# Two alternating attention accumulators, three dense banks, and compressed units placed inside selected units

**Profiler page.** The page is one execution under the profiler, slowest core; times in us unless marked ns, Lnnn a source line. Parts: engine busy times, 40 slices in busy tenths (PEclk is TensorE's granted clock), DMA queues, the critical chain, the costliest instruction groups (busy, mean ns, idle before and its releaser), DMA issues.

```text
span 1213.3 us, 28263 instructions; the slowest of 8 cores (1209.6 to 1213.3 us)
## 1 busy us (share of the span) xinstructions
PE 1106.0 (91%) x9695; PEld 647.5 (53%) x9864; DVE 555.0 (46%) x1196; ACT 746.5 (62%) x1336; POOL 320.8 (26%) x349
## 2 busy tenths in 40 slices
PE   2698999999899999999899998989999899999995
PEld 1346665665665665566556554655554344444442
DVE  3533644544455454455453546555442233433344
ACT  4753677888776888777788865778771113333432
POOL 4211143151360612174414046260407000000000
PEclk9899999999999999999999999999999999999997
DMA  9985500006220300460040009221019941241224
GB/s 235 185 85 54 58 8 20 14 14 61 38 33 25 41 20 6 50 74 9 20 49 12 11 19 135 37 34 30 10 60 203 187 99 35 70 131 43 70 70 156
DMA packets 117782, 76.18 MB, mean 63 GB/s; under 512 B 63117, under 2 KB 110989, under 8 KB 117645
## 3 DMA queue, kind: packets, MB, share of 16 engines
q0 software_dynamic: 88656, 27.42, 23.4%
q1 hardware_dynamic: 28989, 46.95, 13.0%
HBM read 84.98 MB, written 16.78 MB: 84 GB/s over the span
## 4 chain that ended last, share of the span: by engine, by line
PE 75%; issue 7%; ACT 6%; DVE 5%; DMA 4%; POOL 2%; SPq 1%; DVEq 0%; ACTq 0%; POOLq 0%
PE psb L464 17%; PE psb L629 14%; PE psb L540 12%; PE psb L566 7%; PE psb L417 7%; PE psb L438 5%; PE psb L603 4%; DMA s_wt<-wpb 3%; PE psb L426 2%; PE psb L543 2%; PE psb L530 1%; ACT s_Pb L727 1%; ACT s_Q L672 1%; DMA s_xt<-x 1%; PE psb L560 1%
## 5 line engine op out<-in xcount | busy, mean ns | idle before, releaser
L727 ACT ACTIVATE s_Pb<-psb 128x512 bf16<-128x512 f32 (+1 forms) x864 | 489.8, 579 | 176.6 <-PE psb L543 104.2
L464 PE MATMUL psb<-s_hT,s_wc 128*128 128x512 bf16 x969 | 296.4, 380 | 19.4 <-ACT s_Q L672 4.6
L566 PEld LDWEIGHTS psb<-s_V,s_Pb 128*128 128x128 bf16 x3296 | 209.5, 98 | 147.9 <-issue 5.2
L566 PE MATMUL psb<-s_V,s_Pb 128*128 128x65 bf16 x3296 | 241.4, 193 | 11.2 <-ACT s_Pb L727 3.3
L540 PE MATMUL psb<-s_Q,s_KS 128*128 128x512 bf16 (+3 forms) x584 | 194.2, 344 | 0.0
L1036 POOL TENSOR_TENSOR s_prod<-s_O_st,s_coef 128x768 f32<-128x768 f32 x64 | 96.3, 1504 | 343.4 <-DVE s_coef L901 343.4
L417 PE MATMUL psb<-s_hT,s_wa 128*128 128x512 bf16 x480 | 138.5, 393 | 20.3 <-ACT s_hT L657 15.3
L464 PEld LDWEIGHTS psb<-s_hT,s_wc 128*128 128x128 bf16 x1024 | 92.1, 98 | 72.3 <-issue 26.4
L629 PE MATMUL psb<-s_hT,s_wt 128*128 128x512 bf16 x499 | 121.1, 383 | 5.0 <-DVE s_O_st L890 2.2
L890 DVE COPY s_O_st<-psb 128x260 f32<-128x260 f32 x128 | 54.6, 427 | 150.1 <-PE psb L566 149.9
L540 PE MATMUL psb<-s_Q,s_KW 96*128 96x512 bf16 x448 | 118.8, 302 | 2.5 <-DVE s_V L798 2.5
(11 more groups left out here) (124 smaller groups left out, 1482.8 us busy)
## 6 DMA issues: line engine op xcount, KB each, us to landing
s_xt<-x SPq DMA_DIRECT2D x16, 512.0 KB, 17.9
s_wc<-w_in POOLq DMA_DIRECT2D x32, 256.0 KB, 7.1
s_xr<-x SPq DMA_DIRECT2D x16, 512.0 KB, 5.3
out<-s_os SPq DMA_DIRECT2D x16, 512.0 KB, 3.8
s_wa<-w_in POOLq DMA_DIRECT2D x10, 512.0 KB, 6.4
scr_a<-s_oas SPq DMA_DIRECT2D x32, 128.0 KB, 1.8
scr_b<-s_obs SPq DMA_DIRECT2D x16, 256.0 KB, 2.1
s_wt<-w_in POOLq DMA_DIRECT2D x8, 512.0 KB, 21.5
```

Source lines behind the costliest of these rows:

```text
L464: mm = tensor.matmul(bank[:, :], wc[s][:, k, :], hT[:, k, tcols(j.b)], start=(k == 0), stop=(k == 7))
L566: mm = tensor.matmul(acc[:, i * 65:(i + 1) * 65], P[:, at:at + 128], V2s[s.g % 2][:, p.kt, vb, :], start=(s.first and p.off == 0 and i == ...
L727: scalar.activation(P[:, 0:s.width], bank[:, 0:s.width], AF.Exp).then_inc(s_exp, 1)
```

**Timings so far.**

- median of 3 runs: 1219.45 us (1219.24 to 1325.89)
- the profiled execution's own time: 1214.32 us
- its span on the slowest core: 1213.3 us (all cores 1209.6 to 1213.3)
- TensorE busy: 1106.0 us, 91%
- ScalarE busy: 746.5 us, 62%
- VectorE busy: 555.0 us, 46%
- granted TensorE clock, mean of the cores: 0.984 to 0.986

**Reference program.**

```python
h = rmsnorm(x, norm_w)                       # (2048, 1024) per core
proj = h @ w_in                              # 9776 columns, split
y_a = short_conv_mixer(h_a, b_a, c_a, z_a, conv_w, conv_b) @ w_proj_a
# attention: 16 heads in 4 groups that share K and V, head size 64, ALiBi
p_cmp = masked_softmax(q @ kc.T - slopes * dist_c)      # 127 compressed keys
o_cmp = p_cmp @ vc
imp = (p_cmp @ overlap).sum(over the 4 heads of a group)
top_idx = top_k(imp, 8)                      # 8 blocks of 64 keys per query
o_s = softmax over the selected blocks;  o_w = softmax over the last 512 keys
o = gates[0]*o_cmp + gates[1]*o_s + gates[2]*o_w
y_b = (o * silu(z_b)) @ w_proj_b
x = x + (sigmoid(g0)*y_a + sigmoid(g1)*y_b) @ w_out
out = rmsnorm(x, final_norm_w)
```

**Change tried.** The accumulators become two banks (psb3, psb4), and window and selected units take them alternately. A compressed unit is put inside each selected unit, after its third step (after its first where the unit has three steps), and uses the other accumulator; its head index is that of the selected unit around it. The bank that is freed goes to the dense jobs, whose ring becomes three (psb5 to psb7). Each first step carries in `before` the unit that held its accumulator last, and waits for that one's read-out: `s_ci` for a compressed unit, `s_O` for another.

```diff
-Step = namedtuple("Step", "n kind G g tg hl pieces width first last unit c w")
+Step = namedtuple("Step", "n kind G g tg hl pieces width first last c w acc before")
...
 def _plan_steps():
-    segs, n, unit, c, w = {}, 0, 0, 0, 0
-
-    def add(seg, kind, G, hl, banks):
-
-        nonlocal n, unit, c, w
+    segs, n, c, w = {}, 0, 0, 0
+    held = {}
+
+    def step(seg, kind, G, hl, rs, first, last, acc):
+
+        nonlocal n
         tg = G % 4
+        pieces, off = [], 0
+        for r in rs:
+            lo, hi = (0, 3) if kind == "c" else (max(0, r), min(3, r + 4) if kind == "w" else 3)
+            pieces.append(Piece(4 * tg + r, r, lo, hi, off))
+            off += 128 * (hi - lo + 1)
+        segs.setdefault(seg, []).append(
+            Step(n, kind, G, G // 4, tg, hl, tuple(pieces), off, first, last, c, w, acc, held.get(acc) if first else None))
+        n += 1
+        if last:
+            held[acc] = (kind, c if kind == "c" else w)
+
+    def compressed(seg, G, hl, acc):
+        nonlocal c
+        step(seg, "c", G, hl, (0,), True, True, acc)
+        c += 1
+
+    def add(seg, kind, G, hl, banks, nxt=None):
+
+        nonlocal w
+        acc = w % 2
         for pos, rs in enumerate(banks):
-            pieces, off = [], 0
-            for r in rs:
-                lo, hi = (0, 3) if kind == "c" else (max(0, r), min(3, r + 4) if kind == "w" else 3)
-                pieces.append(Piece(4 * tg + r, r, lo, hi, off))
-                off += 128 * (hi - lo + 1)
-            segs.setdefault(seg, []).append(
-                Step(n, kind, G, G // 4, tg, hl, tuple(pieces), off, pos == 0, pos == len(banks) - 1, unit, c, w))
-            n += 1
-        unit += 1
-        if kind == "c":
-            c += 1
-        else:
-            w += 1
+            step(seg, kind, G, hl, rs, pos == 0, pos == len(banks) - 1, acc)
+            if nxt is not None and pos == (0 if len(banks) == 3 else 2):
+                compressed(seg, nxt, hl, 1 - acc)
+        w += 1
     for hl in range(4):
-        add(-1, "c", 0, hl, [(0,)])
+        compressed(-1, 0, hl, hl % 2)
     for G in range(16):
         tg = G % 4
         for hl in range(4):
             add(G, "w", G, hl, [(-1,), (0,), (-4, 1), (-3, 2), (-2, 3)] if tg else [(0,), (1, 3), (2,)])
         for hl in range(4):
-            add(G, "s", G, hl, [(r,) for r in range(-4 * tg, 1)] + [(1, 3), (2,)])
-            if G < 15:
-                for nxt in ((0, 1), (2,), (3,), ())[hl]:
-                    add(G, "c", G + 1, nxt, [(0,)])
+            add(G, "s", G, hl, [(r,) for r in range(-4 * tg, 1)] + [(1, 3), (2,)], G + 1 if G < 15 else None)
     return segs
...
-            slot = 2 + k % 4 if seg < 0 else 6 + (k - n_front) % 2
+            slot = 2 + k % 4 if seg < 0 else 5 + (k - n_front) % 3
...
-            elif j.seg == 0 and pos < 2:
+            elif j.seg == 0 and pos < 3:
...
     def pe_pv(s):
         tensor.wait_ge(s_exp, s.n + 1)
-        P, acc = Pbs[s.n % 4], PS[3 + s.unit % 3]
-        if s.first and s.unit >= 3:
-            old = [o for o in STEPS if o.unit == s.unit - 3 and o.last][0]
-            if old.kind == "c":
-                tensor.wait_ge(s_ci, old.c + 1)
+        P, acc = Pbs[s.n % 4], PS[3 + s.acc]
+        if s.before:
+            kind, i = s.before
+            if kind == "c":
+                tensor.wait_ge(s_ci, i + 1)
             else:
-                tensor.wait_ge(s_O, old.w + 1)
+                tensor.wait_ge(s_O, i + 1)
         if s.kind == "c":
             m = 32 * s.tg + 31
             for i in range(4):
...
-        dense = pe_dense(DENSE, 2)
+        dense = pe_dense(DENSE, 3)
...
-        for j in DENSE[-2:]:
+        for j in DENSE[-3:]:
...
-        c, acc = s.c, PS[3 + s.unit % 3][:, 0:388].rearrange("p (i c) -> p i c", i=4)
+        c, acc = s.c, PS[3 + s.acc][:, 0:388].rearrange("p (i c) -> p i c", i=4)
...
-                           PS[3 + s.unit % 3][:, 0:260].rearrange("p (i c) -> p i c", i=4)).then_inc(s_O, 1)
+                           PS[3 + s.acc][:, 0:260].rearrange("p (i c) -> p i c", i=4)).then_inc(s_O, 1)
```

**Estimate beforehand.** The prediction took TensorE to bound the attention, with only waits able to move. From 1219.5 us it took 23 for dense waits and added 8 and 2 for accumulators: 1206 us, between 1182 and 1226.

**After the run.** Run time went down by 1.2%.

The changed kernel takes 1203.28 us (median of 4 runs, 1202.09 to 1205.44) against 1219.35 us before: a ratio of 0.9879, with a 95% interval of 0.9867 to 0.9892. That is 1.2% faster, and inside the 2% that was given 0.59. The profiled execution took 1202.09 us, with a span of 1201.0 us on the slowest core.

What follows compares the result with a forecast made beforehand.

Steps and rivals of the forecast that it cites:

- the 2% that was given 0.59: Whole kernel's time: within 2% of before, chance 0.59; faster by over 2% had 0.30, slower by over 2% 0.11.
- What bounds the kernel, and what kind of time can move: Attention: TensorE bounds it, a two-dense-part step takes 0.77 us with gapless matmuls; work stays the same, only waits move.
- The gain from the third dense bank: Dense jobs' first matmuls: most waits for the read-out two jobs before go, some hidden ones too; 23 us gained.
- The loss at the accumulators: Attention accumulators, wanted again sooner: 0.5 us for each of 16 compressed units, 8 us, plus 2 us for longer units.
- Later selection costs nothing: Selection in the attention, coming later after the change: claimed to add no time.
- The way to the slower side: Attention: VectorE's backlog holds two accumulators at nearly every unit, 47 us less the 23, ending at 1243 us.

**Why the prediction was right, and where its reasons were not.**

**What bounds the kernel, and what kind of time can move.** The prediction said that TensorE bounds the attention and that only waits can move. This held. A step of a long selected unit took 0.77 us before and 0.76 after, and the chain that ended last went from 75% to 83% TensorE.

**The gain from the third dense bank: 23 us predicted.** It was put together from visible waits of dense jobs, about 20 us, and a small allowance for those hidden in the modelled ends of matmuls. The segments whose selected units have 7, 11 or 15 steps did become 22.7 us shorter. The main cause of the outcome is this bank: with the dense jobs back on two banks and all else as changed, the kernel took 1222.33 us against 1218.82 us before the change (ratio 1.0023), where the change itself has a ratio of 0.9879. In the attention the bank is worth 789.0 - 772.0 = 17.0 us, so this term was about 6 us too large. In the long-unit segments the bank is worth 18.6 us, and in those with three-step units it cost 2.0 us. The other 4.1 us of the long-unit segments' gain come with the new place and the two accumulators: the place alone, with three accumulators and two dense banks, made the segments of 11 steps 8.2 us shorter and those of 3 and 7 steps longer, and came out even as a whole (1219.52 us, ratio 1.0004). The prediction gave the place no gain at all. The Trainium skill, page "Perfetto Trace Analysis", section "Matmuls", says that independent matmul groups should rotate through different banks, so that the read-out of one overlaps the next. Here two banks already rotated, and the third was still worth 17.0 us; the waits that two banks bring back end at read-outs by ScalarE and VectorE.

**The loss at the accumulators: 8 us predicted for short selected units, 2 us for the others.** The size came out right for the change as a whole: the four segments with three-step selected units lost 8.8 us, and in the other segments the waits for accumulators come to 2.2 us. The step of the prediction that failed is the reason given for the 8 us. It charged 0.5 us for each of 16 compressed units, because VectorE would be late to copy out a bank that is wanted one or two steps later, with two accumulators instead of three. But two accumulators instead of three, all else alike, cost these segments only 119.2 - 118.5 = 0.7 us, measured with two dense banks. Moving the compressed units alone, with three accumulators and two dense banks, had already cost them 6.1 us.

Most of the loss came from VectorE being held, not late. The compressed result goes into one of two staging buffers, and GpSimd was still reading that buffer for the segment before the one that was running. Put into the first selected unit instead of behind it, the compressed unit ended at 329.37 us, and GpSimd let go of the buffer at 333.78. VectorE stood idle for 5.68 us, and the accumulator that it could not read out stopped TensorE for 3.21 us. With a third staging buffer for these segments alone the kernel took 1197.84 us (ratio 0.9824), and the four segments fell from 121.2 back to 112.2 us, as before the change. So the staging buffer cost 9.0 us there.

What the prediction charged exists too, but is smaller. With the third staging buffer TensorE still waits six times in these segments for VectorE to read out the unit before, 4.9 us in all. The longest, 2.3 us in the thirteenth segment, has VectorE behind a dense job. The sum of 112.2 us hides this, because waits of dense jobs are gone in exchange, such as one of 3.29 us in the thirteenth segment: that segment took 31.1 us against 33.1 before the change, the fifth 27.4 against 26.2.

In the trace before, the hold by GpSimd was to be seen: the same copy waited 0.17 us for GpSimd, so it started as soon as the buffer was free, and any earlier start had to wait. The prediction did not ask what the moved read-out writes to, only what it reads.

**"Later selection costs nothing".** The prediction thought of the compressed unit that moved later. The trouble came from the first one, which moved earlier.

**The way to the slower side: VectorE's backlog holds nearly every unit, 47 us.** It did not come. The two accumulators in place of three, all else alike, cost 2.8 us of the attention. Even with the compressed units behind the selected units again, two accumulators and three dense banks took 1201.97 us (ratio 0.9854), no slower than the change. So two accumulators are nearly enough in either place, and the move of the compressed units was not what made the third dense bank possible, as had been thought.

**A part that no one counted: the clock.** On one core after the change the granted clock was 0.83 of full speed from 520 to 540 us, around the ninth segment's wait of about 3 us, and that segment took 30.4 us there; on another core the clock stayed at 1.00 in the same stretch, and the segment took 28.9 us. So on some cores such a wait came with some 1.5 us of slower matmuls on top of its own length.

**In sum**, 1206 us were predicted and 1203.28 measured. The cause of the gain was right. That the sum came so near is in part luck: taken apart, the third bank was worth 17.0 us and not 23, and the two accumulators cost 2.8 us and not 10, errors of 6 and 7 us that cancel. The loss of the short-unit segments was right in size, but most of it came from a buffer that the prediction did not look at.

**What to carry to other kernels.**

Count the banks for whom the bounding engine waits: one bank taken from the accumulators, at a cost of 2.8 us, and given to a ring of two whose read-outs queue on busy engines, was worth 17.0 us. When a read-out is moved earlier, follow it to what it writes as well as to what it reads, and look for a wait near zero in the trace: a copy that waits 0.17 us for another engine comes just in time and has no room to come sooner. Test each part of a change by itself; here the part that looked like the condition for the rest brought nothing.

**What the runs showed of the hardware.**

The granted clock often fell right after a long wait of TensorE, but not always, and not only then. The ninth segment's wait after the change on two cores, each with the stretch around it (us, TensorE busy, then the other engines, the granted clock as the third number from the end, DMA share, GB/s), first the core whose clock fell, then the one whose clock did not:

```profile
526.63 0.38 PE L575 MATMUL psb<-s_V,s_Pb 128*128 128x65 bf16 x4 [3.22 <-DVE s_impacc L878]
...
520.00:540.00 20.00, 16.41 (x157) 10.58 (x158) 9.10 (x31) 10.04 (x20) 11.20 (x13) 0.83 0.64 60
```

```profile
528.34 0.28 PE L575 MATMUL psb<-s_V,s_Pb 128*128 128x65 bf16 x4 [3.19 <-DVE s_impacc L878]
...
520.00:540.00 20.00, 15.52 (x176) 10.44 (x175) 9.40 (x32) 11.01 (x21) 12.65 (x15) 1.00 0.55 51
```

The kernel before had one such wait in its attention, and the stretch behind it ran at 0.72 of the full clock, that is, partly at the lower of the two levels of 1.2 and 2.4 GHz:

```profile
733.35 0.38 PE L464 MATMUL psb<-s_hT,s_wc 128*128 128x512 bf16 x1 [3.29 <-DVE s_zsil L777]
```

```profile
733.00:739.00 6.00, 5.65 (x34) 2.77 (x36) 2.34 (x8) 1.58 (x4) 4.07 (x5) 0.72 1.49 131
```

The same program with waits at the same points got a dip on one core and none on another, so a wait of this length does not always bring one. Nor is it needed: with the third staging buffer no wait of TensorE between 314 and 345 us was longer than 0.9 us, and the clock still fell on six of the eight cores:

```profile
335.00:345.00 10.00, 8.43 (x93) 6.48 (x91) 5.71 (x16) 4.47 (x9) 2.27 (x3) 0.83 0.65 94
```

The Trainium skill, page "TensorE: Matmul & The Clock Gate", section "HAM oscillation — how this bites in real kernels", says that idle gaps of TensorE throw it back to the slower clock. The falls behind waits of 3.2 and 3.3 us agree; the core that kept its clock at 1.00 through a wait of 3.19 us does not. The mean granted clock of the eight cores over the span, 0.984 to 0.986 before, was 0.974 to 0.984 after, so a little of the gain was given back.

A second thing: GpSimd's pace did not change with the rest. Its products in the fifth segment start 4.22 us apart after the change (328.09 and 332.31) and before it (329.60 and 333.82). VectorE's idle time before the copy that waits for GpSimd there was 4.41 us with two dense banks and 5.68 us with three, where TensorE came to the compressed unit earlier against GpSimd's pace.
